# A chain of attention, feed-forward and delta-rule layers: the delta rule's pair matrices in 64 x 64 blocks, and more attention steps per quarter of an output projection

**Trace summary.** The page is one execution under the profiler, slowest core; times in us unless marked ns, Lnnn a source line. Parts: engine busy times, 40 slices in busy tenths (PEclk is TensorE's granted clock), DMA queues, the critical chain, the costliest instruction groups (busy, mean ns, idle before and its releaser), DMA issues.

```text
span 1257.5 us, 17586 instructions
## 1 busy us (share of the span) xinstructions
PE 1223.9 (97%) x6864; PEld 1021.7 (81%) x6864; DVE 857.8 (68%) x1452; ACT 706.3 (56%) x1159; POOL 200.2 (16%) x234
## 2 busy tenths in 40 slices
PE   6999999989999999999899999999989999999998
PEld 5878778766888888877688888889879877888887
DVE  5586647663797778675469887777787366765554
ACT  6545565554766656666467666576652334745442
POOL 2084306450000000161110000010045000000000
PEclk9999999999999999999999999999999999999999
DMA  7643335431365554543327555553322224465551
GB/s 268 264 167 135 134 101 190 146 104 65 109 226 201 201 189 180 181 164 101 101 98 277 209 178 184 177 205 132 134 96 72 96 89 179 166 205 189 180 198 67
DMA packets 28578, 199.94 MB, mean 159 GB/s; under 512 B 3200, under 2 KB 3216, under 8 KB 5200
## 3 DMA queue, kind: packets, MB, share of 16 engines
q1 hardware_dynamic: 27504, 194.03, 44.2%
q0 software_dynamic: 848, 4.49, 1.0%
q10 hardware_dynamic: 144, 0.30, 0.1%
HBM read 196.19 MB, written 2.62 MB: 158 GB/s over the span
## 4 chain that ended last, share of the span: by engine, by line
PE 85%; DVE 6%; ACT 4%; POOL 2%; issue 1%; DMA 1%; POOLq 0%; SPq 0%; DVEq 0%; ACTq 0%
PE ps L2084 25%; PE ps L2117 20%; PE ps L2247 17%; PE ps L2251 9%; PE ps L2332 2%; PE ps L2102 2%; DVE wl L1612 2%; POOL small L1195 2%; PE ps L2150 1%; PE ps L2175 1%; PE ps L2190 1%; PE ps L2137 1%; ACT wh L1350 1%; PE ps L2200 1%; PE ps L2192 1%
## 5 line engine op out<-in xcount | busy, mean ns | idle before, releaser
L1612 DVE TENSOR_TENSOR wl<-raw,wh 128x1024 fp32r<-128x1024 f32 (+1 forms) x366 | 441.1, 1232 | 40.3 <-ACT wh L1350 40.3
L1350 ACT ACTIVATE wh<-raw 128x1024 fp32r<-128x1024 f32 (+1 forms) x366 | 373.0, 1049 | 104.6 <-PE ps L2084 63.0
L2084 PE MATMUL ps<-wh,XX 128*128 128x512 f32 (+1 forms) x1056 | 285.3, 403 | 1.5 <-ACT XX L1366 0.8
L2247 PE MATMUL ps<-XX,wh 128*128 128x512 f32 x960 | 239.9, 392 | 0.0
L2084 PEld LDWEIGHTS ps<-wh,XX 128*128 128x128 f32 x1056 | 189.2, 190 | 39.7 <-issue 4.1
L1195 POOL TENSOR_TENSOR small<-small,keep 128x16 f32<-128x16 f32 (+2 forms) x36 | 84.5, 2347 | 785.8 <-DVE small L1625 460.5
L2247 PEld LDWEIGHTS ps<-XX,wh 128*128 128x128 f32 x960 | 174.1, 189 | 32.1
L2084 PE MATMUL ps<-wl,XX 128*128 128x512 f32 (+1 forms) x528 | 142.1, 391 | 1.8 <-DVE wl L1612 1.6
L2251 PEld LDWEIGHTS ps<-XX,wl 128*128 128x128 f32 x960 | 130.7, 190 | 11.3 <-DVE wl L1612 2.1
L2251 PE MATMUL ps<-XX,wl 128*128 128x256 f32 x960 | 134.2, 283 | 1.2 <-DVE wl L1612 1.2
L2117 PE MATMUL ps<-wh,HH 128*128 128x512 f32 x392 | 123.7, 397 | 1.5 <-ACT HH L1417 1.5
(11 more groups left out here) (225 smaller groups left out, 1339.7 us busy)
## 6 DMA issues: line engine op xcount, KB each, us to landing
raw<-in_w SPq DMA_DIRECT2D x181, 1024.0 KB, 4.9
scr<-arena POOLq DMA_DIRECT2D x1, 1536.0 KB, 9.4
raw<-in_w SPq DMA_DIRECT2D x2, 528.0 KB, 4.0
x<-in_xr SPq DMA_DIRECT2D x2, 512.0 KB, 6.5
x<-in_x SPq DMA_DIRECT2D x2, 512.0 KB, 8.1
arena<-scr POOLq DMA_DIRECT2D x1, 1024.0 KB, 11.9
out<-x SPq DMA_DIRECT2D x4, 256.0 KB, 2.4
arena<-in_c POOLq DMA_DIRECT2D x1, 908.0 KB, 5.1
```

Of the source, the lines that this page charges most:

```text
L1350: s.activation(K.wh[n % RING][:, o], K.raw[n % RAW][:, o], ACT.Copy).then_inc(S["hi"], 1)
L1612: v.tensor_tensor(K.wl[n % RING][:, o], K.raw[n % RAW][:, o], K.wh[n % RING][:, o].bitcast(F32), ALU.subtract).then_inc(S["lo"], 1)
L2084: e = pe.matmul(o, xa[:, 4 * si + j, t], wt[:, j, :], start=i == 0 and si == 0, stop=i == 11 and si == 1, skip_group_check=True)
L2247: e = pe.matmul(K.bank[b], h[:, k, cols], K.XX[:, k], start=k == 0, stop=False, skip_group_check=True)
```

**Starting point.**

| what | value |
|---|---|
| time, median of 3 runs | 1258.42 us (1258.21 to 1258.72) |
| the profiled execution's own time | 1259.61 us |
| its span in the profile | 1257.5 us |
| TensorE busy | 1223.9 us, 97% |
| TensorE weight loads | 1021.7 us, 81% |
| VectorE / ScalarE / GpSimd busy | 857.8 / 706.3 / 200.2 us |
| chain that ended last, on TensorE | 85% of the span |
| delta rule in the trace | about 905 to 1019 us |

**Reference program.**

```python
C = DN_CHUNK                      # 64, so 4 chunks
a_mat = jnp.where(strict_lower, jnp.einsum("bhncd,bhnsd->bhncs", k_beta, kc) * decay, 0.0)
lhs = a_mat + jnp.eye(C, dtype=a_mat.dtype)
rhs = jnp.concatenate([v_beta, k_beta * jnp.exp(gc)[..., None]], axis=-1)
sol = lax.linalg.triangular_solve(lhs, rhs, left_side=True, lower=True, unit_diagonal=True)
u, w = sol[..., :DV], sol[..., DV:]
qk = jnp.einsum("bhncd,bhnsd->bhncs", qc, kc) * decay

def step(state, inp):
    q_i, k_i, u_i, w_i, g_i, qk_i = inp
    v_new = u_i - jnp.einsum("bhck,bhkv->bhcv", w_i, state)
    o_i = (jnp.einsum("bhck,bhkv->bhcv", q_i * jnp.exp(g_i)[..., None], state)
           + jnp.einsum("bhcs,bhsv->bhcv", qk_i, v_new))
    g_last = g_i[..., -1]
    k_dec = k_i * jnp.exp(g_last[..., None] - g_i)[..., None]
    state = state * jnp.exp(g_last)[..., None, None] + jnp.einsum("bhck,bhcv->bhkv", k_dec, v_new)
    return state, o_i
```

**Patch.** Five things change. (1) The pair matrices of the delta rule are held as two 64x64 blocks per head, stacked on the partitions, so that a tile has 256 columns where it had 512; their products run as pairs of 64x64 products (`blocks`), and the elementwise work on them has half the columns. (2) `warm` before the first level issues 2 and 1 products, where it issued 2 and 6. (3) In a step of the scan all products with the state come first, then all with the pair matrix. (4) `wide` of the first two chunks of the first two mixers lets the attention take one more step after each quarter. (5) The sums of the q and k norms go to GpSimd's power by token tile, in two calls of 8 columns, where one call had 16.

```diff
@@ -289,6 +294,15 @@
                 self.hiq.remove(g)
         if self.late and prepare:
             self.hurry()
+
+    def attend(self):
+
+        while self.loq:
+            try:
+                next(self.loq[0])
+                break
+            except StopIteration:
+                self.loq.popleft()
 
...
@@ -469,6 +483,8 @@
                 if tt == 1 and hf == 1:
                     self.split(n + RING)
                 self.pump(not last or not tt + hf)
+                if alone:
+                    self.attend()
 
     def attention(self, a, hg, ready, values, finish):
         n, base = a.per, a.per * hg
@@ -517,7 +533,8 @@
             self.add("qk_square", a, n, u, early)
 
             def go():
-                self.add("qk_sum", a, n)
+                self.add("qk_sum", a, n, 0)
+                self.add("qk_sum", a, n, 1)
                 yield
                 yield
                 self.add("qk_rope", a, n, u, early, 0)
@@ -578,7 +595,7 @@
                     q[0] += 1
         for i in range(2):
             self.until((a.name, i))
-            self.wide(2 * i, self.at[a.name, i], i == 0, False, "x")
+            self.wide(2 * i, self.at[a.name, i], i == 0, False, "x", True)
         self.until((a.name, 2))
         self.border(4, (a.name, 2), 6, (a.name, 3), lambda: self.until((a.name, 3)))
         self.drain()
...
@@ -854,8 +871,13 @@
     return ap.rearrange("p (t n) -> p t n", t=2)
 
 
-def fourth(s, tt):
-    return bc(s[:, 4 * tt:4 * tt + 4].unsqueeze(2), [P, 4, P])
+def fourth(s, tt, n=P):
+    return bc(s[:, 4 * tt:4 * tt + 4].unsqueeze(2), [P, 4, n])
+
+
+def heads_of(t):
+
+    return bc(t.unsqueeze(1), [P, 4, 64])
 
 
 def by_head(t, block, tt, d):
...
@@ -1204,9 +1228,9 @@
             W.wait_ge(S["xnew"], 4 * (m - 1) + 1)
         g.dma_start(a.table, K.dram[a.name]).then_inc(a.S["table"], 16)
 
-    def qk_sum(a, n):
-        W.wait_ge(a.S["sum"], n + 1)
-        power(a.ss, 16).then_inc(a.S["rs"], 1)
+    def qk_sum(a, n, tt):
+        W.wait_ge(a.S["sum"], 2 * n + tt + 1)
+        power(a.ss[:, 8 * tt:8 * tt + 8], 8).then_inc(a.S["rs"], 1)
 
     def qk_rope(a, n, u, early, tt):
         blocks = qk_units(a.ng)[n % len(qk_units(a.ng))]
...
         W.wait_ge(S["rot"], r + 1)
         W.wait_ge(c.S["T"], 2 * (n - 1) + tt + 1)
         if n >= 2:
             W.wait_ge(S["rot"], at["second", n - 1, tt, 1] + 1)
-        s.activation(c.Ar[:, tt, :], K.bank[4 + r % 4], ACT.Copy).then_inc(c.S["tx"], 1)
+        s.activation(c.Ar[:, tt, :], K.bank[4 + r % 4][:, 0:SEQ], ACT.Copy).then_inc(c.S["tx"], 1)
 
     def dn_qe(c, tt, r):
         W.wait_ge(S["rot"], r + 1)
         s.activation(c.QE[:, :, tt * P:tt * P + P], h4(K.bank[4 + r % 4]), ACT.Copy).then_inc(c.S["qe"], 1)
 
     def dn_apply(c, tt, rs):
-        W.wait_ge(S["rot"], rs[1] + 1)
+        W.wait_ge(S["rot"], rs[2] + 1)
         W.wait_ge(S["rot"], at["first", 4, tt] + 1)
-        s.activation(c.Er[:, tt, :], K.bank[4 + rs[1] % 4], ACT.Copy).then_inc(c.S["ap_a"], 1)
+        for x in range(2):
+            t = s.activation(h4(c.Er[:, tt, :])[:, :, 64 * x:64 * x + 64], h4(K.bank[4 + rs[1 + x] % 4][:, 0:SEQ]), ACT.Copy)
+        t.then_inc(c.S["ap_a"], 1)
 
     def scan(c, n, k, r):
         row = slice(64 * (n % 2), 64 * (n % 2) + 64)
...
+    def qk_sum(a, n, tt):
+        ss = a.ss[:, 8 * tt:8 * tt + 8]
+        W.wait_ge(a.S["sq"], 2 * n + tt + 1)
+        v.tensor_reduce(ss, v3(a.sq[n % 2][tt]), AX.X, ALU.add).then_inc(S["v_own"], 1)
         W.wait_ge(S["v_own"], own.up())
-        v.tensor_scalar(a.ss, a.ss, 64 * EPS, None, ALU.add).then_inc(a.S["sum"], 1)
+        v.tensor_scalar(ss, ss, 64 * EPS, None, ALU.add).then_inc(a.S["sum"], 1)
 
     def qk_rope(a, n, u, early, tt):
         blocks = qk_units(a.ng)[n % len(qk_units(a.ng))]
         v5 = lambda ap: ap.rearrange("p (j s h d) -> p j s h d", j=2, s=2, d=64)
-        W.wait_ge(a.S["rs"], n + 1)
+        W.wait_ge(a.S["rs"], 2 * n + tt + 1)
         W.wait_ge(a.S["tab"], 1)
         q, b = a.sq[n % 2][tt], a.qn[tt]
         if n:
...
+    def dn_aq(c, tt, r):
+        d, dt, kq = h4(c.DM[:, tt, :]), h4(c.DT[:, tt, :]), h4(K.bank[4 + r % 4])
         W.wait_ge(c.S["dm"], 2 * tt + 1)
-        v.tensor_tensor(h4(d), h4(d), bc(c.tab["strict"].unsqueeze(1), [P, 4, P]), ALU.mult).then_inc(S["v_own"], 1)
+        v.tensor_tensor(d, d, heads_of(c.tab["strict"]), ALU.mult).then_inc(S["v_own"], 1)
         W.wait_ge(S["v_own"], own.up())
-        v.tensor_tensor(h4(d), h4(d), fourth(c.beta, tt), ALU.mult).then_inc(S["v_own"], 1)
+        v.tensor_tensor(d, d, fourth(c.beta, tt, 64), ALU.mult).then_inc(S["v_own"], 1)
         W.wait_ge(S["v_own"], own.up())
-        v2 = lambda ap: ap.rearrange("p (h n) -> p h n", h=2)
-        for hp in range(2):
-            hs, b = slice(256 * hp, 256 * hp + 256), v2(K.bank[4 + rs[hp] % 4])
-            W.wait_ge(S["rot"], rs[hp] + 1)
-            v.tensor_tensor(v2(c.Ar[:, tt, hs]), b[:, :, 0:P], v2(d[:, hs]), ALU.mult).then_inc(c.S["aq"], 1)
-            W.wait_ge(c.S["dtp"], tt + 1)
-            v.tensor_tensor(v2(c.QKTv[:, tt, hs]), b[:, :, P:SEQ], v2(dt[:, hs]), ALU.mult).then_inc(c.S["aq"], 1)
+        W.wait_ge(S["rot"], r + 1)
+        v.tensor_tensor(h4(c.Ar[:, tt, :]), kq[:, :, 0:64], d, ALU.mult).then_inc(c.S["aq"], 1)
+        W.wait_ge(c.S["dtp"], tt + 1)
+        v.tensor_tensor(h4(c.QKTv[:, tt, :]), kq[:, :, 64:P], dt, ALU.mult).then_inc(c.S["aq"], 1)
 
     def level(c, n):
-        return bc(c.tab["lev"][:, P * n:P * n + P].unsqueeze(1), [P, 4, P])
+        return heads_of(c.tab["lev"][:, 64 * n:64 * n + 64])
 
     def dn_at(c, tt, r):
-        q, idb = h4(c.T[:, tt, :]), bc(K.ident.unsqueeze(1), [P, 4, P])
-        W.wait_ge(c.S["aq"], 8)
+        q, idb = h4(c.T[:, tt, :]), heads_of(c.tab["ident2"])
+        W.wait_ge(c.S["aq"], 4)
         W.wait_ge(c.S["at"], tt + 1)
-        v.tensor_tensor(q, h4(c.Ar[:, tt, :]), bc(c.tab["lev0t"].unsqueeze(1), [P, 4, P]), ALU.mult).then_inc(S["v_own"], 1)
+        v.tensor_tensor(q, h4(c.Ar[:, tt, :]), heads_of(c.tab["lev0t"]), ALU.mult).then_inc(S["v_own"], 1)
         W.wait_ge(S["v_own"], own.up())
         v.tensor_tensor(q, idb, q, ALU.subtract).then_inc(c.S["T"], 1)
         if tt == 1:
...
@@ -2325,6 +2347,14 @@
         claim(b)
         return b, K.bank[b]
 
+    def blocks(o, left, right):
+
+        for h in range(4):
+            q = slice(64 * h, 64 * h + 64)
+            for row in BLOCKS:
+                t = pe.matmul(o[row, q], left[row, q], right[row, q], start=True, stop=True, skip_group_check=True)
+        return t
+
     def four(o, left, right):
 
         for h in range(4):
@@ -2357,30 +2387,35 @@
         W.wait_ge(c.S["spread"], tt + 1)
         b, o = rot(rs[2])
         for h in range(4):
-            t = pe.matmul(o[:, h * P:h * P + P], c.ARG[:, tt, h * P:h * P + P], c.tab["cum"], start=True, stop=True, skip_group_check=True)
+            for x, row in enumerate(BLOCKS):
+                t = pe.matmul(o[row, 64 * h:64 * h + 64], c.ARG[row, tt, 64 * h:64 * h + 64], c.tab["cum"][row, row], start=True, stop=True, skip_group_check=True)
         t.then_inc(S["rot"], 1)
         read[b] = [(c.S["sub"], tt + 1)]
 
-    def dn_aq(c, tt, rs):
+    def dn_aq(c, tt, r):
+
         W.wait_ge(c.S["kq"], 2 * tt + 2)
-        for hp in range(2):
-            b, o = rot(rs[hp])
-            for h in range(2):
-                kq = c.KQ[:, tt, 2 * hp + h, :]
-                t = pe.matmul(o[:, h * SEQ:h * SEQ + SEQ], kq[:, 0:P], kq, start=True, stop=True, skip_group_check=True)
-            t.then_inc(S["rot"], 1)
-            read[b] = [(c.S["aq"], 4 * tt + 2 * hp + 2)]
+        b, o = rot(r)
+        for h in range(4):
+            kq = c.KQ[:, tt, h, :].rearrange("p (w n) -> p w n", w=2)
+            for row in BLOCKS:
+                t = pe.matmul(o[row, h * P:h * P + P], kq[:, 0, row], kq[:, :, row], start=True, stop=True, skip_group_check=True)
+        t.then_inc(S["rot"], 1)
+        read[b] = [(c.S["aq"], 2 * tt + 2)]
 
     def dn_at(c, tt, r):
-        W.wait_ge(c.S["aq"], 4 * tt + 3)
+        W.wait_ge(c.S["aq"], 2 * tt + 1)
         b, o = rot(r)
-        turn4(o, c.Ar[:, tt, :]).then_inc(S["rot"], 1)
+        for h in range(4):
+            for row in BLOCKS:
+                t = pe.matmul(o[row, 64 * h:64 * h + 64], c.Ar[row, tt, 64 * h:64 * h + 64], K.ident[row, row], start=True, stop=True, skip_group_check=True)
+        t.then_inc(S["rot"], 1)
         read[b] = [(c.S["at"], tt + 1)]
 
     def dn_first(c, n, tt, r):
         b, o = rot(r)
         if n == 1:
-            warm(b, 2 + 4 * tt)
+            warm(b, 2 - tt)
         if n > 1:
             W.wait_ge(c.S["te_p"], 2 * (n - 1) + tt)
         elif tt:
@@ -2388,7 +2423,7 @@
         else:
             W.wait_ge(c.S["te_p"], 1)
         W.wait_ge(c.S["T"], 2 * (n - 1) + tt + 1)
-        four(o, c.ring[n % 2][tt], c.T[:, tt, :]).then_inc(S["rot"], 1)
```

(90 more changed lines are left out.)

4 lines of the change are left out of this document (1 added, 3 removed).

**Forecast.** TensorE, 97% busy, was taken as the bound. Delta rule 7 us net, first mixer's rope 2.5 us and moved attention steps perhaps 1.5 us were summed to 11 us: 1247.4 us, 8 times in 10 within 1239 to 1256.

**Effect.** Faster: a run takes 1.2% less time than it did.

The kernel takes 1242.66 us (median, 1241.19 to 1242.96) where it took 1258.32 us beside it; the ratio is 0.9876, with a 95% interval of 0.9861 to 0.9890. It is 15.7 us faster. The prediction said 1247.4 us, within 1239 to 1256.

The account below looks back on a forecast made before the run.

Parts of the forecast that it names:

- the price of a group: Delta rule's solve: a group of products falls from 0.95 to some 0.77 us; over 28 groups 5 us gained.
- what was to be given back: Delta rule: apply, q and k products and the turn get more or longer instructions, 3 us lost in all.
- Idle products and masks: Before the solve: idle products shrink from 12 to 2, with VectorE's masks halved too; 2.5 us gained.
- Scan order: Delta rule's scan: ordering by shape cuts three steps from 2.9 to 2.1 us each; 2.4 us gained.
- Attention: Mixers: earlier rope ends first mixer's wait, 2.5 us; attention steps moved over both mixers, perhaps 1.5 us.
- The way to the other side: Solve: alternating corners costs 0.18 us an instruction, adding 55 us, near 1305 us; any slower result got 0.07.

**Why the prediction was right in direction and 4.7 us too high.**

**The main cause.** The kernel became 15.7 us faster, and most of it comes from the delta rule's solve, whose products of four 128x128 pair matrices became products of 64x64 blocks that alternate between the upper-left and the lower-right corner of TensorE. Instructions in different corners run at the same time. Three groups, each of four heads' products, take 1.55 us where they took 2.59, and the 28 groups of the solve together some 14.8 us where they took about 24.4 (three stand alone at 0.61 us, two pairs at 1.08, seven triples at 1.55; before by the same count from the timeline), 9.6 us less. With the very same number and size of instructions all in one corner, three groups take 2.94 us and the kernel 1255.4 us: the 28 groups take 27.8 us (1.07, 2.01 and 2.94 us by the same count), 3.4 more than with full matrices. So the gain is the overlap, not the smaller size; nor is it the halved work of the other engines, which this kernel keeps. With the four products of each corner in a row it took 1247.2 us: about half the groups' gain is lost (three groups in 2.05 us), by the reading that only the seams between corners overlap. The Trainium skill says in "TensorEngine Tiling (Array Packing)", section "Key Properties", that different tiles can load weights and multiply in parallel. For two diagonal corners the traces agree, with 0.032 us an instruction against 0.061 in one corner. For the two halves of the rows at full width they do not show it: in the apply, 16 such instructions of 64 columns take 1.04 us, 0.065 us each.

**The step that was mis-sized: the price of a group.** The prediction's largest term was the solve: 28 groups at 0.77 us after and 0.95 before, 5 us gained. What was measured is 0.53 us after and 0.87 before (14.8 and 24.4 us over 28), 9.6 us gained. The price after came from the first mixer's scores, 20 instructions in 1.09 us, as if it were that of a small instruction; but that row is a mix of 16 small and 4 wide ones, and the prediction had no term for instructions in different corners running at the same time. The price before was the busy length of a row, 2.84 us for 24 instructions, which holds the end of the last one; from start to start it is 2.59. The term is 4.6 us too small and so accounts for the 4.7 us that the forecast was too high. That the rest adds up is in part luck: what was to be given back was set some 2 us too high (by the stretches the delta rule got 13.5 us shorter, where solve, idle products and scan alone give 14.5), and the attention brought 1.4 us less than forecast.

**Idle products and masks: right.** The prediction gave 2.5 us to the ten idle instructions that went, since VectorE's masks in front of the next group got shorter too. From idle products to the next group it is 0.63 us where it was 3.01, and with the old number put back the kernel took 1245.1 us, 2.4 us more. VectorE's masks in front of that group are halved (0.94 and 0.83 us against 1.76 and 1.64), and no wait took the place of the idle products.

**Scan order: right.** The prediction gave 2.4 us to issuing all products of one shape before those of the other. A step's 16 instructions take 2.03 us in two blocks of one shape and 2.89 in alternating shapes; with the old order alone put back the kernel took 1245.6 us, about 3 us more. Alternating corners of one shape is cheap and alternating shapes is dear. The same section of the Trainium skill says that a change of the tiling mode, not of the tile, drains TensorE. The traces agree, with about 0.14 us at each change (2.89 - 2.03 = 0.86 us over six changes more). The first group of the solve behind full-width products shows the same price: it takes 0.61 us, a further one 0.47.

**What was to be given back: too dear.** The prediction set 3 us for the products of q and k, the turn by a real product and the apply. The stretch with the first two got 0.60 us shorter: the q and k products of a tile take 1.02 us instead of 1.54, with as many columns in all. There 16 instructions alternate between the two halves of TensorE's columns, and 8 of the same size in one half take 1.02 us too, so the halves overlap. The turn takes 0.61 us instead of 0.36. The apply takes 2.06 us a tile, where two full groups took 1.70; its half that alternates between rows shows no overlap (16 instructions in 1.04 us). Small groups behind full-width products start some 0.1 us later each time (1.01 us from the last four wl products to the group, before 0.92).

**Attention: right in size for the first mixer by another way, wrong for the second.** The term was 4 us, and 2.6 us came. The prediction had the rope (the rotation of q and k) of the last unit come earlier. It did not. GpSimd, timeline, before and after:

```profile
275.18 2.00 POOL L1220 TENSOR_TENSOR arena<-arena 128x32 f32<-128x32 f32 x4 [1.91 <-DVE arena L1680]
...
274.82 2.01 POOL L1244 TENSOR_TENSOR arena<-arena 128x32 f32<-128x32 f32 x4 [3.46 <-DVE arena L1705]
```

Counted from the turn at the start of that stretch, it began at 9.99 us before and at 10.48 after. The split sum did end sooner (271.35 us against 273.27), but the rope then waited 3.46 us for VectorE. What vanished is TensorE's idle wait in front of it, because attention work now lies there; 1.65 us of shorter waits stand where 3.32 us did. Without the extra steps and with the split sum the wait of 3.00 us was back and the kernel took 1244.5 us; with one sum and the extra steps it took 1242.5. In the second mixer the split sum gained 1.1 us in the traces, and the extra steps lost it again: with them the output projection took 48.2 us in the kernel after, without them 46.3, through waits of 1.3 and 0.6 us for ScalarE and a granted clock of 0.53 to 0.61 for 4 us behind them. By these rows the steps would do best in the first mixer alone; that was not tried.

**The way to the other side**, the prediction's strongest rival, was that alternating corners would cost what alternating shapes does, 0.18 us an instruction and 1305 us in all. It did not happen: an instruction took 0.032 us. Both costs are now told apart, by corner and by shape.

**What to carry to other kernels.**

A matrix with two independent diagonal blocks is worth splitting on TensorE only if the products of the two blocks overlap, and they do so best when they alternate between corners, product by product: the same instructions in one corner cost more than the full matrix did (27.8 us against 24.4), and four products in a row in each corner lost half the gain. Keep products of one shape together, and products of one shape but different corners mixed. Before adding work from an attention pipeline between other work, look at what the added step needs: two neighbouring steps of one chain move a wait, and may cost the clock besides.

**What the runs showed of the hardware that was not expected.**

- Some instructions overlap even when each corner's four products stand in a row, by the reading at the seams between them: a further group costs 0.58 us, against 0.93 in one corner and 0.47 alternating.
- Both corners write into the same bank of PSUM, where TensorE's sums stand, on different partitions, and that did not keep them apart (48 instructions in 1.55 us).
- Halves of the columns overlap as corners do (16 instructions with 128 columns in 1.02 us, 8 in one half in 1.02); halves of the rows at full width did not in the one place that has them (16 with 64 columns in 1.04 us, though they write different banks).
- The drop of the granted clock behind two short waits in the second mixer comes and goes between kernels that have the same instructions and waits there; it is worth 1.6 us (48.19 against 46.55).
